# Second block's first mixer: the projection reads x times the norm's weights, and the root mean square comes in behind it

**Trace summary.** How to read it: one execution, slowest core, us unless ns; L and a number is a source line. 1 busy time by engine, 2 the same in 40 slices (tenths; PEclk the granted TensorE clock), 3 DMA queues, 4 the chain that set the end, 5 groups by cost and what they waited for, 6 DMA issues and landing times.

```text
span 2634.4 us, 32573 instructions
## 1 busy us (share of the span) xinstructions
PE 2516.1 (96%) x11718; PEld 2018.7 (77%) x11718; DVE 1116.1 (42%) x1491; ACT 623.3 (24%) x1196; POOL 1585.3 (60%) x1341
## 2 busy tenths in 40 slices
PE   7999788999999999988999999999998998999998
PEld 2777466888888886777888888888887787888886
DVE  4333765446333214576533323333213576533311
ACT  3221532112111102363211101111101565211100
POOL 1523145666666775434666677666675764666675
PEclk9999898999999999998999999999999999999999
DMA  6311542332323332101333333333332321333332
GB/s 230 137 35 56 176 152 79 97 96 96 96 96 96 99 108 73 60 1 39 102 98 98 97 104 103 97 96 96 103 103 81 97 74 41 95 97 100 97 104 80
DMA packets 68929, 249.07 MB, mean 95 GB/s; under 512 B 7536, under 2 KB 10096, under 8 KB 68208
## 3 DMA queue, kind: packets, MB, share of 16 engines
q1 hardware_dynamic: 63936, 232.81, 28.1%
q10 hardware_dynamic: 4912, 15.16, 1.6%
HBM read 245.85 MB, written 2.10 MB: 94 GB/s over the span
## 4 chain that ended last, share of the span: by engine, by line
PE 89%; DVE 5%; ACT 3%; issue 1%; POOL 1%; DMA 1%; SPq 0%; DVEq 0%; ACTq 0%; POOLq 0%
PE pb L403 70%; PE pb L891 3%; PE pb L834 2%; PE pb L637 1%; PE pb L577 1%; PE pb L786 1%; PE pb L877 1%; DVE tiny L1467 1%; PE pb L444 1%; PE pb L550 1%; PE pb L508 1%; PE pb L754 1%; ACT tb L1079 1%; PE pb L594 1%; PE pb L862 1%
## 5 line engine op out<-in xcount | busy, mean ns | idle before, releaser
L403 PE MATMUL pb<-ar,w_hi 128*128 128x512 f32 x5504 | 1708.1, 392 | 11.5 <-DVE ar L1342 4.3
L403 PEld LDWEIGHTS pb<-ar,w_hi 128*128 128x128 f32 x5504 | 1030.4, 188 | 243.1 <-issue 15.6
L403 PE MATMUL pb<-ar,w_lo 128*128 128x512 f32 x2752 | 1072.1, 390 | 0.0
L313 POOL TENSOR_TENSOR w_lo<-raw,w_hi 128x1024 fp32r<-128x1024 f32 x396 | 989.4, 2498 | 33.1
L403 PEld LDWEIGHTS pb<-ar,w_lo 128*128 128x128 f32 x2752 | 517.1, 188 | 108.8
L309 POOL TENSOR_TENSOR still<-still 128x1 f32<-128x1 f32 x396 | 79.4, 201 | 818.4 <-PE pb L403 607.0
L310 POOL TENSOR_SCALAR w_hi<-raw 128x1024 fp32r<-128x1024 f32 x396 | 420.7, 1062 | 0.0
L1604 DVE TENSOR_TENSOR tb<-pb,nb 128x512 f32<-128x512 f32 x88 | 60.9, 692 | 400.8 <-PE pb L403 400.8
L1525 DVE SCALAR_TENSOR_TENSOR x<-pb,x 128x512 f32<-128x512 f32 x48 | 36.5, 760 | 381.9 <-PE pb L403 381.9
L1610 DVE TENSOR_TENSOR ar<-tb,ar 128x512 f32 x88 | 154.8, 1759 | 92.4 <-ACT ar L1137 92.4
L1137 ACT ACTIVATE ar<-tb 128x512 f32 x88 | 55.7, 633 | 512.7 <-DVE tb L1607 512.7
(11 more groups left out here) (203 smaller groups left out, 2282.2 us busy)
## 6 DMA issues: line engine op xcount, KB each, us to landing
raw<-wstream SPq DMA_DIRECT2D x444, 512.0 KB, 3.6
x<-xt ACTq DMA_DIRECT2D x2, 2048.0 KB, 9.6
tb<-dft ACTq DMA_DIRECT2D x1, 2048.0 KB, 10.9
out<-x ACTq DMA_DIRECT2D x8, 256.0 KB, 2.2
rt<-nbias ACTq DMA_DIRECT2D x4, 384.0 KB, 3.3
nb<-nbias ACTq DMA_DIRECT2D x4, 384.0 KB, 3.2
tb<-ctxt ACTq DMA_DIRECT2D x1, 1024.0 KB, 13.6
rt<-rope ACTq DMA_DIRECT2D x1, 1024.0 KB, 5.8
```

The lines of the kernel that those rows point to most:

```text
L313: pool.tensor_tensor(w_lo[:, n % SPLIT, :], raw[:, j, :], w_hi[:, n % SPLIT, :].bitcast(F32), ALU.subtract).then_inc(s_split, 1)
L403: mm = pe.matmul(pb[:, bank, :], W[a][:, n % SPLIT, k * P:(k + 1) * P], rhs(b, k0 + k), start=(first and k == 0 and i == 0), stop=(last an ...
```

**Old kernel.**

- median of 3 runs: 2634.68 us
- the profiled execution, its time: 2636.19 us
- the profiled execution, its span: 2634.4 us
- TensorE matmul busy: 2516.1 us (96%)
- VectorE busy: 1116.1 us (42%)
- ScalarE busy: 623.3 us (24%)
- GpSimd busy: 1585.3 us (60%)
- chain that ended last: TensorE 89%, VectorE 5%, ScalarE 3%
- stretch 1010 to 1020 us: matmul busy 6.64 us, VectorE 8.76 us, mean granted clock 0.54
- stretch 1030 to 1060 us: matmul busy 30.00 us, VectorE 16.95 us, mean granted clock 1.00

**Computes.**

```python
def rms_norm_2(x, g):
    y = xf * lax.rsqrt(jnp.mean(xf * xf, axis=-1, keepdims=True) + EPS)
    return y * g

# second_block, layer 0
h = rms_norm_2(x, ffn1_norm[0])
x = x + 0.5 * swiglu(h, ffn1_w_gate[0], ffn1_w_up[0], ffn1_w_down[0])     # "ffn0"
h = rms_norm_2(x, mix_norm[0])                                            # norm "n3"
proj = h @ even_w_in                                                      # "even2"
# heads A: q and k get a norm over each head's 64 channels, then the axial rotation; v as it is
qa, ka = apply_axial_rope_2(rms_norm_2(qa, q_gain)), apply_axial_rope_2(rms_norm_2(ka, k_gain))
# heads B: q and k get the one-dimensional rotation alone; v as it is
qb, kb = apply_rope(qb), apply_rope(kb)
```

**Patch.** The norm n3 joins LATER, so the high and low parts of x · g are written in the tail of ffn0, and the pass over the 8 tiles ahead of the projection is gone (on ScalarE and VectorE). The matmul for the sum of squares stands in the middle of the projection's second group, in bank 5. VectorE makes a row eps · (mean(x²) + eps) from it. For the five groups with a head norm, VectorE adds that row to the heads' means (one new operation of 128x512 each), and ScalarE's logarithm reads this sum. ScalarE works out s once, into `acc`; VectorE multiplies both tables of the one-dimensional rotation by it (two operations, ahead of the third group's work), and the copy of V out of PSUM becomes a product with it.

```diff
-        LATER = {"n2": ("ffn1_g", 0), "n4": ("ffn2_g", 0), "n5": ("ffn1_g", 8), "n7": ("ffn2_g", 8)}
+        LATER = {"n2": ("ffn1_g", 0), "n3": ("mix_g", 0), "n4": ("ffn2_g", 0), "n5": ("ffn1_g", 8), "n7": ("ffn2_g", 8)}
...
# TensorE, even2_tile(m)
                 def extras():
+                    if m == 1:
+                        sum_squares("n3", 5)
                     if 1 <= m <= 10:
                         qk_extra(12 + m - 1)
...
# ScalarE, qk_rest
-                if gain is not None:
+                if gain is not None and c >= 12:
+                    act.wait_ge(s_qms, c - 12 + 1)
+                    act.activation(sd, sd, ACT.Ln).then_inc(s_qrs, 1)
+                elif gain is not None:
                     act.wait_ge(s_qss, calls_before(c, "norm") + 1)
                     act.activation(sd[:, 0:n], pb[:, 6 if n == TOK else 5, 0:n], ACT.Ln, scale=1.0 / DH, bias=eps_col)\
                         .then_inc(s_qrs, 1)
+                if gain is not None:
                     act.wait_ge(s_qrs, 2 * calls_before(c, "norm") + 1)
                     act.activation(nb[:, 4, 0:n], sd[:, 0:n], ACT.Exp, scale=-0.5).then_inc(s_qrs, 1)
...
# ScalarE, tail
-                norm_rstd(norm)
+                if norm != "n3":
+                    norm_rstd(norm)
...
             ffn("ffn0")
-            hi_tiles("n3")
...
# ScalarE, loop over the projection's groups
                 qk_rest(c, dest[m])
+                if m == 0:
+                    act.wait_ge(s_eps, 1)
+                    norm_rstd("n3", 5, dst=acc)
...
# VectorE
+            def qk_mean(c):
+                if c == 12:
+                    dve.wait_ge(ns["ss"], norm0("n3", "ss") + 1)
+                    dve.tensor_scalar(tb[:, 5, :], pb[:, 5, :], EPS / D, EPS * EPS, ALU.mult, ALU.add)\
+                        .then_inc(s_eps, 1)
+                    dve.wait_ge(s_eps, 1)
+                else:
+                    dve.wait_ge(s_qrs, 2 * calls_before(c, "norm"))
+                    dve.wait_ge(ns["rs"], norm0("n3", "rs") + 1)
+                dve.wait_ge(s_qss, calls_before(c, "norm") + 1)
+                dve.scalar_tensor_tensor(sd, pb[:, 6, :], 1.0 / DH, tb[:, 5, :], ALU.mult, ALU.add).then_inc(s_qms, 1)
...
             def qk_done(c, evacuated, hi, lo):
+                if c >= 12 and gain is not None:
+                    qk_mean(c)
...
             ffn("ffn0")
-            norm_tiles("n3", lambda k: vcol("mix_g", k))
...
             def v_copy(i):
                 dve.wait_ge(s_group, SPL0["even2"] + 11 + i)
-                dve.tensor_copy(tb[:, 6 + i, :], pb[:, 2 + i, :]).then_inc(s_ev, 1)
+                dve.tensor_tensor(tb[:, 6 + i, :], pb[:, 2 + i, :], acc, ALU.mult).then_inc(s_ev, 1)
...
                 dve.wait_ge(s_group, SPL0["even2"] + m + 1)
+                if m == 2:
+                    dve.wait_ge(ns["rs"], norm0("n3", "rs") + 1)
+                    for table in (2, 3):
+                        dve.tensor_tensor(rt[:, table, :], rt[:, table, :], acc, ALU.mult).then_inc(s_table, 1)
+                if m == 5:
+                    dve.wait_ge(s_table, 2)
```

More of the change, by code:

```diff
@@ L216, in build @@
         s_lam = sem("lambda_exp")
+        s_eps, s_qms, s_table = sem("n3_eps_row"), sem("qk_means"), sem("tables_scaled")
         at = {n: sem("attn_" + n) for n in ("s", "mx", "e", "r", "p0", "p", "t", "hi", "lo", "o", "ob", "osq", "oss",
```

**Estimate beforehand.** TensorE was taken to bound the kernel on both sides of the seam and to wait in it. 2634.68 - 10.8 (seam) + 0.3 (stalls) = 2624.2 us, range 2621.8 to 2627.0.

**Outcome.** The kernel needs nearly the same time, 0.23% less.

| | before | after |
|---|---|---|
| median of 17 runs each | 2636.2 us (2631.81 to 2640.5) | 2630.65 us (2622.66 to 2633.98) |
| span of the profiled execution | 2634.4 us | 2628.9 us |
| last update of x in ffn0, to the first heads' means | 19.92 us | 9.11 us |
| first heads' means, to the first score product of attention | 64.88 us | 69.02 us |
| that score product, to the end | 1543.5 us | 1546.2 us |

The ratio of the times is 0.9977, with a 95% interval of 0.9969 to 0.9984: the kernel got 5.6 us faster, about half of the 10.5 us that were forecast, and 2630.65 us lies above the range given, which ended at 2627.0.

A forecast was written before the change was run, and what follows sets the result against it.

The forecast's parts named there:

- The saving at the seam: From ffn0's last update of x to the projection's first heads' means: 19.92 us becomes 9.11, a gain of 10.81 us.
- another seam of the same kernel: Seam of ffn1 and ffn2, norm in LATER: 8.25 us for the same work, plus 0.86 for the ones product.
- The added rows: VectorE in the projection: an eps row and five mean rows, about 0.7 us each; mean rows fall into 2.3 us idle.
- The copy of V: The copies of V, in the changed form, were claimed to cost nothing new.
- the price of the two products that scale the rotation tables: VectorE in the projection: two table products, 1.4 to 2 us together, using up the room of one group.
- The room: In the projection, VectorE's gain comes ahead of the rotation product that needs it, with some 2 us to spare.
- the term for stalls: A charge of 0.3 us for stalls from the added work, set against the gain at the seam.
- The strongest way to the other side: Mean-row chain outlasts a group, stalling TensorE 2 us or more in five groups: about 2637 us; slower by over 0.3%: 0.02.

**Why the prediction was half right.**

The forecast was 2624.2 us, with a range of 2621.8 to 2627.0: 10.81 us saved at the seam, and 0.3 us lost to the work that is added. Measured were 2630.65 us, 5.6 us faster than the kernel before, outside the range. Below, "the stretch" is the time from the last update of x in ffn0 to the first score product of attention: 84.80 us before the change, 78.13 us after it. The forecast amounts to 73.99.

- **The saving at the seam held.** The forecast took it from another seam of the same kernel whose norm is built that way already: 9.11 us from the last update of x to the first helper product for heads' means, instead of 19.92. The profile after shows 9.11.
- **The added rows cost nothing, as forecast.** These are the row with eps and the five operations that add it to the heads' means. With the two products that scale the rotation tables left out and all else kept, the kernel took 2624.39 us, and the stretch 73.97 us. The copy of V, which lies behind the stretch, takes 0.69 us as a product with s, as it did as a copy.
- **The step that failed is the price of the two products that scale the rotation tables.** The forecast put them at "1.4 to 2 us" together, fitting into the room of one group, and charged 0.3 us for stalls. They took 1.53 and 2.84 us, and held VectorE for 4.21 us. The room was what the forecast said, 2 us: they start at 1026.09, and without them VectorE would have finished the gain, which the third group's rotation product needs, at 1026.84, while TensorE was free for that product at 1028.85. The gain was ready at 1031.05, so TensorE waited 2.24 us. Behind that wait its clock fell from 2.4 GHz to a mean granted share of 0.56 for 3.9 us (0.50 is 1.2 GHz), which cost 1.90 us more. So the term for stalls, 0.3 us in the sum, was 4.14 us.
- **The main cause of the missing gain** is these 4.14 us in the third group of the projection. Both halves of it were shown, the place and the length. With the same two products moved into VectorE's waits in two different groups, still 2.68 and 1.54 us long, the kernel took 2623.39 us; with the products left in their place but their second factor read from PSUM, 0.67 us each, it took 2625.44 us. In both the stretch is 74.0 us instead of 78.13.
- **Why the products are long:** both operands lie in SBUF, and GpSimd splits weights from SBUF at the same time. Each of the four products of this form, two with the change and two in the kernel with them moved, ended 0.55 us behind the end of a GpSimd operation that was running when it began. With one input in PSUM, beside the same kind of GpSimd work, they took 0.67 us. That is what the Trainium skill, "SBUF — State Buffer", section "SBUF: two separate sides", states: a VectorE operation with two SBUF inputs and a GpSimd operation that reads SBUF take turns on a shared pair of ports, and whoever starts first keeps it for the whole instruction. The traces agree with it in both directions: 1.53 to 2.84 us for the products that started second, and 0.69 us for a subtraction that started 0.1 us ahead of GpSimd's operation. No run keeps GpSimd still beside these two products; that it is GpSimd they wait for rests on the four endings, on the run with PSUM, and on the undisturbed subtraction below.
- **The trace before had the warning.** The operation that writes a low part from x · g (two tiles in SBUF) took 2734 ns on average in the tails, and the subtraction in the feed-forward loop 1759 ns. At the later seam VectorE and GpSimd show it side by side:

```profile
1628.93 2.40 POOL L313 TENSOR_TENSOR w_lo<-raw,w_hi 128x1024 fp32r<-128x1024 f32 x1
...
1629.02 2.85 DVE L1537 SCALAR_TENSOR_TENSOR ar<-x,vec,ar 128x512 fp32r<-128x512 f32 x1 [0.79 <-ACT ar L1098]
```

VectorE's operation ends at 1631.87, 0.54 us behind GpSimd's (1631.33). At the seam that was changed, with GpSimd idle, a subtraction with two inputs in SBUF took 0.69 us:

```profile
1012.48 0.69 DVE L1342 TENSOR_TENSOR ar<-tb,ar 128x512 fp32r<-128x512 f32 x1
```

The forecast took its price from the operations of the projection. Those read PSUM, or stood beside no GpSimd operation that reads, or, as the subtraction at the end of each group, started 0.1 us ahead of it.

- **The strongest way to the other side** that the forecast named was the chain of mean row, logarithm, exponential and product, which would stall TensorE in each of five groups. There was one stall, in one group, from another operation.

Not settled: the times leave a part open. From 2636.2 us, the median of 17 runs of the kernel before, 10.81 us less and 4.14 us more give 2629.5 us, 1.1 us under the measured 2630.65. The traces give 6.67 us for the change (84.80 - 78.13), the runs 5.6 us (ratio 0.9969 to 0.9984) in one comparison and 3.3 us (0.9976 to 0.9996) in the other; and the three kernels without the stall were 8.4 to 10.5 us faster than the kernel before, 10.8 by their traces. Their intervals (0.9950 to 0.9977, 0.9943 to 0.9970 and 0.9950 to 0.9976) all reach into the first of these, so what parts them from the change is the stretch, 74.0 against 78.13 us, more than the whole time. Times of the change spread from 2622.66 to 2633.98 us, with a mean granted clock of 0.985 in the fastest and 0.979 in the slowest. A stall whose cost varies between executions, with the clock, would fit, but both profiles of the change show the same 78.13 us, so that is argued and not shown.

**What to carry to other kernels.**

Price a VectorE operation by what its operands are and by what GpSimd does at that moment: here one with two inputs in SBUF that began during a GpSimd operation ended 0.55 us behind it and took up to 2.84 us, and with one input in PSUM it took 0.67 us. When a reduction is taken off the chain and its factor comes in later, put the late products into the waits of several groups instead of in front of the operation that TensorE waits for next. The slack in front of a product that TensorE needs is worth reading twice: overrunning 2.0 us of it by 2.2 us cost 4.1 us, because the granted clock fell after the wait.

**What the runs showed of the hardware.**

- GpSimd waits for VectorE as well: in the projection its 128x1024 rounding operation took 1.05 us where VectorE was idle or in an operation that reads PSUM, and 1.50 us when it started 0.1 us behind a VectorE subtraction with two inputs in SBUF.
- Behind a wait of TensorE of 2.24 us, after steady work at a granted clock of 1.00, about 3.9 us ran at a mean granted clock of 0.56, and 1.90 us were lost by it. The second profile of the same kernel repeats it: a wait of 2.24 us and 1.91 us lost.
- The same kernel's work behind the first score product took 1546.2 us in one profile and 1540.5 us in another, so a difference of 5 us in the whole time is to be read from the stretch that changed, and not from the span.
